# Norm factors applied after the projections, low parts moved to VectorE, fewer small loads in a two-layer encoder step

### What does this kernel compute?

```python
def rms_norm(x, g):
    y = xf * lax.rsqrt(jnp.mean(xf * xf, axis=-1, keepdims=True) + EPS)
    return (y * g)

def shared_kv(h, g_kv, w_kvf, b_f, g_k):
    proj = rms_norm(h, g_kv) @ w_kvf
    k = rms_norm(proj[..., :KV_WIDTH].reshape(b, n, N_HEADS, HEAD_DIM), g_k)
    v = proj[..., KV_WIDTH:2 * KV_WIDTH].reshape(b, n, N_HEADS, HEAD_DIM)
    logf = jax.nn.log_sigmoid(proj[..., 2 * KV_WIDTH:] + b_f)
...
q = rms_norm((rms_norm(h, g_attn_norm[i]) @ w_q[i]).reshape(b, n, N_HEADS, HEAD_DIM), g_q[i])
```

### What does the change do?

- The norm factor `r2` is not applied to `h` before the query and key/value projections; only the gain is, and the split parts are made straight from `h`. The value and gate products are multiplied by `r2` after the matmuls. Queries and keys need no `r2`, since the norm of each head divides it out; the `EPS` of the head norm is scaled for it (`eps_v`). The sum of squares of `h` is matmulled after the first projection.
- The sums of squares of all 16 heads are gathered on 16 rows of one PSUM bank (`headcols`; a second copy is on rows 32 to 47), so that one root and one reciprocal serve all query heads and one of each all key heads. A matmul with `spread` then brings each factor (as a high and a low part) to the 64 rows of its head.
- The low parts of the projections' 12 weight pieces are made on VectorE.
- The sample's rows are filled with zeros to 128 and taken at full height by transposes and matmuls. Six gains are loaded as rows of 128 and transposed on TensorE, in place of loads of single elements. The first dense weights are split in two halves.
- Query rows for the sample (`QS`) are gathered in four copies at the end of the stage.
- One semaphore serves all dependent steps on VectorE (`then`).

```diff
             sp.dma_start(xtok[0:NS, 2, :], ins["x_sample"][0]).then_inc(S("x_in2"), 16)
+            sp.wait_ge(S("xtok_zero"), 1)
             sp.dma_start(xtok[NS:NS + HIST, 2, :], ins["state_pool"][0, 0]).then_inc(S("x_in2"), 16)
...
-            for dst, src in ((g_kv, ins["g_kv_norm"]), (g_attn, ins["g_attn_norm"][0]), (g_ffn[:, 1], ins["g_ffn_norm"][1])):
-                with nc.allow_non_contiguous_dma(reason="a gain for each feature, 4 KB"):
-                    pool.dma_start(dst[:, :], src.rearrange("(c p) -> p c", p=128)).then_inc(S("gains_in"), 16)
+            for rows in (slice(0, NS), slice(96, 128)):
+                pool.dma_start(g_row[rows, :], ins["g_pool_norm"][0:1].to_broadcast([NS, D])).then_inc(S("g_row"), 16)
...
-            def p_low(g):
-
-                pool.wait_ge(S("p_wh"), g + 1)
-                pool.tensor_tensor(p_part(w_lo, g), p_raw(g), p_part(w_hi, g).bitcast(F32), ALU.subtract)\
-                    .then_inc(S("p_wl"), 1)
-
-            for g in range(3):
-                p_low(g)
-
-            pool.wait_ge(S("ffn_out"), KC)
-            pool.wait_ge(S("p_wl"), 3)
...
             pool.memset(qz[0:64, 1:H:2, :], 0.0).then_inc(S("qz_zero"), 1)
             pool.memset(qz[64:128, 0:H:2, :], 0.0).then_inc(S("qz_zero"), 1)
             pool.wait_ge(S("qz_zero"), 2)
 
-            for g in range(3, 8):
-                p_low(g)
             pool.wait_ge(S("proj_mm"), KC)
             pool.wait_ge(S("f_mm"), 1)
             pool.memset(vtok[:, 2, :], 0.0).then_inc(S("v_zero"), 1)
-            for g in range(8, 12):
-                p_low(g)
+            pool.wait_ge(S("v_zero"), 1)
+            pool.wait_ge(S("head_bc"), 2 * KC)
+            pool.memset(QS[:, :, :], 0.0).then_inc(S("qs_zero"), 1)
             pool.wait_ge(S("logf_tok"), 3)
             pool.dma_start(outs["logf_prompt"][0].rearrange("(t p) h -> p t h", p=128), lo[:, 0:2, :])\
...
             pe.wait_ge(S("const"), IDENT)
-            for t in range(3):
-                pe.wait_ge(S(f"x_in{t}"), 32 if t == 2 else 16)
+            pe.wait_ge(S("gain_rows"), 96)
+            pe.transpose(P[7][:, 0:6 * KC], gain_rows[0:6 * KC, :], ident[0:6 * KC, 0:6 * KC]).then_inc(S("gains_mm"), 1)
+            for t in range(2):
+                pe.wait_ge(S(f"x_in{t}"), 16)
             for c in range(KC):
-                for t in range(3):
-                    r = 128 if t < 2 else NS
-                    m = pe.transpose(P[c][:, 128 * t:128 * t + r], xtok[0:r, t, 128 * c:128 * c + 128], ident[0:r, 0:r])
-                m.then_inc(S("xT_mm"), 1)
+                if c == KC - 1:
+                    pe.wait_ge(S("gains"), 1)
+                for t in range(2):
+                    m = pe.transpose(P[c][:, 128 * t:128 * t + 128], xtok[:, t, 128 * c:128 * c + 128], ident[:, :])
+            pe.wait_ge(S("x_in2"), 32)
+            for c in range(KC):
+                pe.transpose(P[c][:, 256:384], xtok[:, 2, 128 * c:128 * c + 128], ident[:, :]).then_inc(S("xT_mm"), 1)
...
+                if f:
+                    pe.wait_ge(S("ffn_wl"), f)
                 wh, wl = ffn_part(w_hi, f), ffn_part(w_lo, f)
                 for half in range(2):
+                    if f == 0:
+                        pe.wait_ge(S("first_lo"), half + 1)
                     for k in range(KC):
...
-                if i == 7:
-                    for c in range(4):
-                        sum_squares(1, "n2", c)
-            for c in range(4, KC):
-                sum_squares(1, "n2", c)
...
-                    m = products(P[2 + i % 2][:, 0:TOK], [(h, high[:, k, :]), (h, low(k)), (l, high[:, k, :])],
+                    m = products(P[3 - i % 2][:, 0:TOK], [(h, high[:, k, :]), (h, low(k)), (l, high[:, k, :])],
                                  k == 0, k == KC - 1)
                 m.then_inc(S("proj_mm"), 1)
                 return m
 
             def q_low(k):
-                return ul[:, k, :]
+                return ul[:, QL[k], :]
 
             def kv_low(k):
                 return kvl[k // 4][:, k % 4, :]
 
             def head_sums(i):
+
+                c = i % KC
                 pe.wait_ge(S("head_sq"), i + 1)
+                m = mm(P[4 + i // KC][0:48, 0:TOK], headcols[:, 14 - 2 * c:62 - 2 * c], sqh[:, i % 2, :], c == 0, c == KC - 1)
+                m.then_inc(S("head_ss"), 1)
+
+            def head_spread(i):
+
+                c = i % KC
+                pe.wait_ge(S("head_r"), i // KC + 1)
                 if i >= 2:
-                    pe.wait_ge(S("head_rms"), i - 1)
-                mm(P[4 + i % 2][:, 0:TOK], headones[:, :], sqh[:, i % 2, :], True, True).then_inc(S("head_ss"), 1)
-
-
-            pe.wait_ge(S("gains_in"), 176)
-            for t in range(4):
-                m = pe.transpose(P[6][0:H, 128 * t:128 * t + 128], lt[:, t, :], ident[:, :])
-            m.then_inc(S("cache_f"), 1)
+                    pe.wait_ge(S("q_ready" if i < KC + 2 else "k_ready"), i - 1 if i < KC + 2 else i - 1 - KC)
+                mm(P[4 * (i % 2)][:, 0:TOK], spread[:, 2 * c:2 * c + 2, :].rearrange("p h d -> p (h d)"),
+                   head_r[:, i // KC, :], True, True).then_inc(S("head_bc"), 1)
+
             for i in range(2 * KC):
                 if i < KC:
                     proj(i, uqh, q_low, "u_q" if i == 0 else None)
                 else:
                     proj(i, uh, kv_low, "u_kv" if i == KC else None)
+                if i == 0:
+                    for c in range(KC):
+                        sum_squares(1, "n2", c)
+                if i == 1:
+                    pe.wait_ge(S("gains_in"), 128)
+                    for t in range(4):
+                        m = pe.transpose(P[6][0:H, 128 * t:128 * t + 128], lt[:, t, :], ident[:, :])
+                    m.then_inc(S("cache_f"), 1)
                 if i == KC:
                     pe.wait_ge(S("wf_split"), 1)
                     for k in range(KC):
@@ -776,6 +794,8 @@
                     m.then_inc(S("f_mm"), 1)
                 if i >= 1:
                     head_sums(i - 1)
+                if KC + 2 <= i:
+                    head_spread(i - KC - 2)
 
             def v_transposes(c):
                 i = 2 * KC + c
@@ -796,7 +816,12 @@
                 proj(i, uh, kv_low, None)
                 if c == 0:
                     head_sums(2 * KC - 1)
-                if c == 2:
+                if c < 2:
+                    head_spread(c + 6)
+                if 2 <= c < 6:
+                    for j in range(2):
+                        head_spread(KC + 2 * (c - 2) + j)
+                if c == 3:
                     pe.wait_ge(S("lf_ready"), 1)
...
-            for dst, src in ((g_pool, ins["g_pool_norm"][0]), (p_scale, ins["pool_scale"][0]),
-                             (g_ffn[:, 0], ins["g_ffn_norm"][0])):
-                with nc.allow_non_contiguous_dma(reason="a gain for each feature, 4 KB"):
-                    act.dma_start(dst[:, :], src.rearrange("(c p) -> p c", p=128)).then_inc(S("first_gains"), 16)
-            for rows in (slice(0, NS), slice(96, 128)):
-                act.dma_start(g_row[rows, :], ins["g_pool_norm"][0:1].to_broadcast([NS, D])).then_inc(S("g_row"), 16)
+            for i, src in enumerate((ins["g_pool_norm"][0], ins["pool_scale"][0], ins["g_kv_norm"], ins["g_attn_norm"][0],
+                                     ins["g_ffn_norm"][0], ins["g_ffn_norm"][1])):
+                act.dma_start(gain_rows[KC * i:KC * i + KC, :], src.rearrange("(c p) -> c p", p=128)).then_inc(S("gain_rows"), 16)
...
 
             for c in range(KC):
-                if c == 4:
-                    ffn_high(0)
+                if c == 3:
+                    arrived(act, U_GU)
+                if c in (3, 5):
+                    cols = slice(1024 * (c // 5), 1024 * (c // 5) + 1024)
+                    act.activation(w_hi[:, 0, cols].rearrange("p (k n) -> p k n", k=KC), first_raw(cols), ACT.Copy).then_inc(S("first_hi"), 1)
                 act.wait_ge(S("pooled"), c + 1)
                 act.activation(uh[:, c, :], hT[:, c, :], ACT.Copy, scale=g_ffn[:, 0, c:c + 1]).then_inc(S("u_high"), 1)
...
-            def last_squares(sweep):
-                if sweep == 1:
+            def after_sums(sweep):
+                if sweep == 0:
+                    ffn_squares(range(4))
+                else:
+                    act.wait_ge(S("hid_low"), 2 * FC)
+                    q_high(range(4))
                     p_high(0)
                     p_high(1)
-                ffn_squares(sweep)
-
-            sweeps(2, dn_high, hid_high, last_squares)
-            root("n2", 1, 0)
+                    q_high(range(4, KC))
+                    ffn_squares(range(4, KC))
+
+            sweeps(2, dn_high, hid_high, after_sums)
             p_high(2)
-
-            for c in range(KC):
-                act.wait_ge(S("q32"), c + 1)
-                act.activation(uqh[:, c, :], t32[:, c % 2, :], ACT.Copy).then_inc(S("q_high"), 1)
-            act.wait_ge(S("gains_in"), 176)
```

(224 more changed lines are left out.)

179 lines of the change are left out of this document (97 added, 82 removed).

### Where does the old version spend its time?

How to read it: one execution, slowest core, us unless ns; L and a number is a source line. 1 busy time by engine, 2 the same in 40 slices (tenths; PEclk the granted TensorE clock), 3 DMA queues, 4 the chain that set the end, 5 groups by cost and what they waited for, 6 DMA issues and landing times.

```text
span 1328.5 us, 18308 instructions
## 1 busy us (share of the span) xinstructions
PE 1258.7 (95%) x6808; PEld 1083.8 (82%) x6808; DVE 1005.9 (76%) x1068; ACT 782.1 (59%) x798; POOL 127.0 (10%) x128
## 2 busy tenths in 40 slices
PE   7999999977989999899999999999999999999996
PEld 5899999966878677788888888887887888888885
DVE  3755556389938532588888888888889889888996
ACT  2533345543533212577777777777777777777773
POOL 4312000234520000110000000000000000000110
PEclk9999999988999989699999999999999999999999
DMA  9799952331340043399999999999999999999981
GB/s 254 239 408 400 358 185 81 125 126 64 128 154 10 33 163 126 148 386 387 387 393 383 356 389 380 357 389 380 365 383 352 391 377 358 386 368 344 398 316 39
DMA packets 179050, 374.20 MB, mean 282 GB/s; under 512 B 9697, under 2 KB 49649, under 8 KB 178990
## 3 DMA queue, kind: packets, MB, share of 16 engines
q1 hardware_dynamic: 165086, 335.89, 69.8%
q0 software_dynamic: 9536, 33.06, 6.4%
q10 hardware_dynamic: 4368, 4.47, 1.0%
HBM read 341.14 MB, written 32.25 MB: 281 GB/s over the span
## 4 chain that ended last, share of the span: by engine, by line
PE 80%; DVE 12%; issue 4%; ACT 3%; DMA 1%; SPq 0%; DVEq 0%; ACTq 0%
PE P L631 76%; DVE rstd L1537 2%; DVE w_lo L1749 2%; ACT w_hi L1305 2%; DVE regE L1544 1%; PE P L1047 1%; DVE xl L1757 1%; DVE regC L1551 1%; PE P L843 1%; DVE ring L1522 1%; DVE QS L1546 1%; PE P L648 1%; DMA regD<-in_state_pool 1%; DVE hTl L1778 0%; PE P L1014 0%
## 5 line engine op out<-in xcount | busy, mean ns | idle before, releaser
L1749 DVE TENSOR_TENSOR w_lo<-ring,w_hi 128x2048 fp32r<-128x2048 f32 x264 | 603.7, 2291 | 88.0 <-ACT w_hi L1305 87.2
L1305 ACT ACTIVATE w_hi<-ring 128x2048 fp32r<-128x2048 f32 x264 | 506.1, 1922 | 186.3 <-PE P L631 180.9
L631 PE MATMUL P<-w_hi,xh 128*128 128x512 f32 (+1 forms) x768 | 291.0, 379 | 4.2 <-DVE xl L1757 2.8
L631 PE MATMUL P<-w_hi,xl 128*128 128x512 f32 (+1 forms) x768 | 286.5, 373 | 0.0
L631 PE MATMUL P<-w_lo,xh 128*128 128x512 f32 (+1 forms) x768 | 286.3, 373 | 0.0
L631 PE MATMUL P<-uh,w_hi 128*128 128x288 f32 x656 | 198.9, 303 | 11.0 <-issue 3.7
L631 PE MATMUL P<-uh,w_lo 128*128 128x288 f32 x656 | 195.1, 297 | 0.0
L631 PE MATMUL P<-ul,w_hi 128*128 128x288 f32 x592 | 176.7, 298 | 0.0
L631 PEld LDWEIGHTS P<-w_hi,xh 128*128 128x128 f32 x768 | 145.5, 189 | 29.0 <-issue 2.9
L631 PEld LDWEIGHTS P<-w_hi,xl 128*128 128x128 f32 x768 | 145.3, 189 | 25.7
L631 PEld LDWEIGHTS P<-w_lo,xh 128*128 128x128 f32 x768 | 145.6, 190 | 23.7
(11 more groups left out here) (304 smaller groups left out, 1369.7 us busy)
## 6 DMA issues: line engine op xcount, KB each, us to landing
ring<-in_w_moe_gu SPq DMA_DIRECT2D x176, 1024.0 KB, 7.2
ring<-in_w_moe_down SPq DMA_DIRECT2D x88, 1024.0 KB, 6.8
ring<-in_w_ffn_gu SPq DMA_DIRECT2D x22, 1024.0 KB, 16.5
x_rows<-QS POOLq DMA_DIRECT2D x23, 512.0 KB, 12.0
ring<-in_w_ffn_down SPq DMA_DIRECT2D x4, 2816.0 KB, 11.2
y_rows<-QS POOLq DMA_DIRECT2D x19, 512.0 KB, 21.2
ring<-in_w_kvf SPq DMA_DIRECT2D x4, 2048.0 KB, 8.1
ring<-in_w_q SPq DMA_DIRECT2D x2, 2048.0 KB, 8.9
```

Source lines behind the costliest of these rows:

```text
L631: return pe.matmul(out, lhsT, rhs, start=start, stop=stop, **kw)
L1305: act.activation(w_hi[:, n % AHEAD, :], piece(n), ACT.Copy).then_inc(S("a_hi"), 1)
L1749: dve.tensor_tensor(w_lo[:, n % AHEAD, :], piece(n), w_hi[:, n % AHEAD, :].bitcast(F32), ALU.subtract)\
```

### What were the times without the change?

| | before |
|---|---|
| time, median of 3 runs | 1330.69 us |
| lowest and highest | 1329.77, 1331.15 us |
| the profiled execution, and its span | 1330.21 us, 1328.5 us |
| mean granted TensorE clock (1 is full speed) | 0.975 |
| TensorE (PE) busy | 1258.7 us, 95% |
| VectorE (DVE) busy | 1005.9 us, 76% |
| ScalarE (ACT) busy | 782.1 us, 59% |
| GpSimd (POOL) busy | 127.0 us, 10% |
| DMA: moved, packets under 512 B | 374.20 MB, 9697 |

### What was expected?

TensorE, starved by a full VectorE in the projections, was to become the limit there, narrowly; 26 us back there plus 4 at the start minus 2 for spreading gave 28 us less: 1303 us, range 1294 to 1314.

### Faster or slower?

Run time went down by 3.1%.

| | before | after |
|---|---|---|
| median time | 1330.23 us (1329.36 to 1331.15, 4 runs) | 1289.39 us (1285.57 to 1290.75, 4 runs) |
| ratio after to before | | 0.9688, 95% interval 0.9666 to 0.971 |
| the profiled execution, its span | 1330.21 us, 1328.5 us | 1290.75 us, 1287.2 us |
| mean granted clock over the span | 0.975 | 0.986 |
| PE busy | 1258.7 us | 1237.7 us |

The kernel is 40.8 us faster by the medians; the forecast was 27.7 us less and its range ended at 1294 us. The missing clock, (1 - clock) times span, fell from 33 to 18 us in the figures of the table; 1.00 is the level of 2.4 GHz and 0.50 that of 1.2 GHz. The trace of before holds no record of the clock ahead of about 32 us of the span, and its views print 1.00 there, so its 33 us can be too low.

The account below looks back on a forecast made before the run.

Parts of the forecast that it names:

- Projections fed again: Query, key and value projections: VectorE relieved, TensorE narrowly the limit; 26 of 32 us idle time and missing clock back.
- the spreading matmuls: Projections: the 16 matmuls that bring head factors to their rows cost 2 to 3 us.
- The feared delay of both product banks by weights' low parts: Every projection: low parts queued ahead of evictions on VectorE, TensorE waits over 2 us more each; 1340 us, slower 0.02.
- The start: Ahead of the first dense product: padding, transposed gains and halves of the first dense weights return 4 us.

### Why was the forecast wrong?

**The main cause.** The kernel went from 1330.2 to 1289.4 us, 40.8 us less. Half of it, 20.9 us, was gained in the query, key and value projections, where TensorE had waited for VectorE. Two parts of the change take away the same loss. With GpSimd's 12 low parts alone moved to VectorE, the old kernel took 1311.3 us, 19.4 us less, and the stage 15.6 us less. While GpSimd made a low part (4.6 us), a VectorE scaling with two SBUF tensors, 0.5 us by itself, took up to 4.84 us; 16 scalings of query heads had a mean of 1.31 us, and 0.515 us once GpSimd was still. VectorE spends 12 times 2.29 = 27 us on the low parts and yet TensorE gets its two product banks back in time. The other 3.8 of the 19.4 us lie outside the stage, 3.0 of them in attention and router at a granted clock of 0.99 in place of 0.95. The second cause is the rows filled with zeros: with short operands put back in the gathering alone the new kernel took 1294.7 us (+5.3), and with them back at the start alone 1296.1 us (+6.7), 12.0 us together. These three make 31.4 of the 40.8 us.

**Projections fed again: right, a little too high.** The forecast took TensorE's 24 us of idle time and 8 us of lost clock in the stage, and expected 26 us back less 2 us for the spreading matmuls, so 24. The stage from the last dense sum to the first probabilities went from 135.8 to 114.9 us, 20.9 us. The mechanism was the one named: VectorE full with reciprocals and with operations stretched beside GpSimd. VectorE was busy 65.7 us of the 95.2 us between 261.0 and 356.2 us, so it was no longer the limit, and TensorE waited under 4 us. The feared delay of both product banks by weights' low parts did not come.

**Which part of it did the work: the forecast left it open.** It put the moved norm and GpSimd's work in one sum. Each does most of it alone: with the low parts on VectorE and the old norm the stage took 120.2 us (15.6 us less), and with the norm behind the products and GpSimd's low parts 123.2 us (12.6 us less); together 20.9 us, so some 7 us are taken away by either. That is why the low parts, put on GpSimd again in the new kernel, cost 8.2 us (1297.6 us) and not 19.4, and why the new form is worth only 5.3 us of the stage on top. The traces show one reason for the overlap: the new form takes the head's factor from PSUM, and such a scaling ran in 0.52 us in the middle of a low part of GpSimd.

**The start: mis-sized, 4 us against 9.8.** The forecast gave padding, gains and the split of the first weights 4 us together, reading the chain of waits for loads and for the 2.2 us low part. The first load's wait hardly moved (9.2 to 8.6 us). The 48 records of the bands, every third matmul of which was 47 partitions high, went from 14.4 to 8.8 us, and the sum had no price for that. With the short rows back the first dense product started 6.6 us later; with the first weights split whole, 2.6 us later. With the 0.6 us of the load these make the 9.8 us. The trace of before could have raised the question: the band records, of at most 143 columns, started 14.4/48 = 0.30 us apart, while the 32 records of products right behind them, twice as wide and of the same number type, took 8.95/32 = 0.28 us each.

**The gathering ahead of the experts: left out, 7.2 us.** The forecast had no term for the stretch between the projections and the experts. The diff also fills the sample's rows there, and 48 records of gathering matmuls went from 15.1 to 8.1 us. The reason is in the main the change of height between one matmul and the next: at the same granted clock of 0.50, loads in the alternating order took 0.31 us each, full ones 0.22 us, and short ones kept in groups 0.22 us again. This missing term, with the start, is what put the time below the range: 5.8 + 7.2 = 13.0 us, of the 13.6 us by which the forecast of 1303 us missed. The projections' 3.1 us too much are made up by 1.8 us in the dense layer, where the granted clock from 40 to 60 us was 1.00 in place of 0.91, and 1.8 us in attention and router, where it was 0.97 in place of 0.95; no run was made for either. That these cancel is luck.

**What stays open.** Of the 40.8 us, 9.4 are not shown by a run of their own, and the shares above depend on the order in which the parts are put in. The two halves of the first weights moved the first dense product by 2.6 us but left no difference in the total. Gain loads as rows were not tried alone. How much of the padding's gain is the change of height and how much the clock that rises sooner behind it was not separated by a run. An estimate from the loads at clock 0.50: 12 full loads of the gathering took 2.63 us, so 48 take 10.5 us, and of the 7.0 us saved 4.5 are height and 2.5 clock; 25 full loads of the bands took 5.62 us, so 48 take 10.8 us, and of the 5.7 us 3.6 are height and 2.0 clock.

### What carries over to other kernels?

When TensorE waits for VectorE, look at whether VectorE's operations have two lengths; if the long ones end when a GpSimd operation ends, move GpSimd's work to VectorE even if VectorE is nearly full, or give the VectorE operations an operand in PSUM. Don't let short operands alternate with full ones on TensorE: fill them with zeros to full height or group them. When a diff touches a stage in passing, price it from the rows of that stage too, by the time of one matmul against that of its like elsewhere. Where two parts of a change remove one wait, test each alone in the old kernel and not only by taking it out of the new one.

### What was not expected of the hardware?

- 8 matmuls of 32 partitions among 24 cost 6.1 us (14.19 against 8.07 us) where they alternate, and 1.3 us (9.38 us) where they come in groups; at each change between 32 and 128 partitions in the alternating order the weight loads stand still for 0.22 us. The slower clock has a part in these times.
- A reciprocal of 128x288 from SBUF to SBUF was not stretched: the one at 345.75 us of the old trace took 1.95 us in the middle of a low part of GpSimd (345.01 to 349.69 us), and all 16 had a mean of 1.95 us, while a scaling with two SBUF tensors took up to 4.84 us. A cast from SBUF to SBUF, of one input too, was: the two of 48x288 had a mean of 3.4 us with the low parts on GpSimd.
- The granted clock was 0.50 in the whole of the old gathering, with TensorE shown as busy throughout, and came back within it once the operands were full. Part of each gain above comes through the clock.
- The new kernel scatters more (1285.6 to 1290.8 us) than the old one (1329.4 to 1331.2 us), and its variants by up to 8.2 us, with mean clocks of 0.979 to 0.992.
